# Attention of a hybrid decoder block in blocks of two steps instead of single steps with a lag of three

**Profiler page.** How to read it: one execution, slowest core, us unless ns; L and a number is a source line. 1 busy time by engine, 2 the same in 40 slices (tenths; PEclk the granted TensorE clock), 3 DMA queues, 4 the chain that set the end, 5 groups by cost and what they waited for, 6 DMA issues and landing times.

```text
span 437.9 us, 7316 instructions
## 1 busy us (share of the span) xinstructions
PE 417.7 (95%) x2768; PEld 339.7 (78%) x2768; DVE 283.0 (65%) x641; ACT 200.8 (46%) x394; POOL 170.5 (39%) x93
## 2 busy tenths in 40 slices
PE   5898999999999999969999999999999999999994
PEld 5686888898778777737777778888888888888994
DVE  3779997899999998987898952071071171170544
ACT  6744577824234667696467432222222222231433
POOL 0354242443369501244241354454454454454430
PEclk9999999999999999979999999999999999999999
DMA  8996946534841254100101113934333333333105
GB/s 286 146 250 175 164 144 191 159 82 123 257 96 49 49 99 145 49 1 3 48 4 47 49 49 103 330 80 110 99 86 106 97 88 104 98 96 97 48 1 192
DMA packets 71746, 48.19 MB, mean 110 GB/s; under 512 B 20368, under 2 KB 67104, under 8 KB 71712
## 3 DMA queue, kind: packets, MB, share of 16 engines
q1 hardware_dynamic: 71408, 47.39, 41.7%
q10 hardware_dynamic: 304, 0.33, 0.2%
HBM read 43.20 MB, written 4.19 MB: 108 GB/s over the span
## 4 chain that ended last, share of the span: by engine, by line
PE 62%; DVE 22%; ACT 6%; SPq 3%; issue 3%; DMA 2%; POOL 1%; POOLq 1%; DVEq 0%; ACTq 0%
PE bank L1063 17%; PE bank L1065 16%; PE bank L1064 16%; DVE bank L1471 5%; DVE X L1471 5%; PE bank L1366 4%; PE bank L1345 3%; PE bank L1327 3%; DMA raw<-in_w_in 2%; DVE s5p L1471 1%; PE bank L1358 1%; ACT w_hi L786 1%; ACT z L1006 1%; DVE X L1691 1%; DVE prob L1815 1%
## 5 line engine op out<-in xcount | busy, mean ns | idle before, releaser
L737 POOL TENSOR_TENSOR w_lo<-raw,w_hi 128x1024 fp32r<-128x1024 f32 (+3 forms) x56 | 134.3, 2398 | 192.5 <-ACT w_hi L786 160.0
L1063 PE MATMUL bank<-hT_lo,w_hi 128*128 128x512 f32 x288 | 115.0, 399 | 2.9 <-DVE CT L1601 1.8
L1065 PE MATMUL bank<-hT_hi,w_hi 128*128 128x512 f32 x288 | 112.3, 390 | 0.0
L1064 PE MATMUL bank<-hT_hi,w_lo 128*128 128x512 f32 x288 | 112.2, 390 | 0.0
L786 ACT ACTIVATE w_hi<-raw 128x1024 fp32r<-128x1024 f32 (+2 forms) x56 | 58.4, 1043 | 72.9 <-PE bank L1065 71.9
L1063 PEld LDWEIGHTS bank<-hT_lo,w_hi 128*128 128x128 f32 x288 | 54.1, 188 | 16.5 <-issue 5.7
L1065 PEld LDWEIGHTS bank<-hT_hi,w_hi 128*128 128x128 f32 x288 | 54.1, 188 | 11.5
L1064 PEld LDWEIGHTS bank<-hT_hi,w_lo 128*128 128x128 f32 x288 | 54.1, 188 | 10.4
L993 ACT ACTIVATE prob<-prob,nmax 128x128 f32<-128x128 f32 (+2 forms) x64 | 35.3, 553 | 25.3 <-DVE nmax L1815 25.3
L1022 ACT ACTIVATE tmp<-bank 128x512 f32<-128x512 f32 x16 | 9.6, 597 | 59.6 <-PE bank L1065 57.2
L1884 DVE SCALAR_TENSOR_TENSOR tmp<-tmp,bank 128x512 f32<-128x512 f32 x8 | 5.5, 688 | 44.6 <-ACT tmp L1022 44.6
(11 more groups left out here) (252 smaller groups left out, 766.4 us busy)
## 6 DMA issues: line engine op xcount, KB each, us to landing
raw<-in_w_in SPq DMA_DIRECT2D x28, 512.0 KB, 3.8
raw<-in_w_in SPq DMA_DIRECT2D x16, 256.0 KB, 3.8
raw<-in_w_out SPq DMA_DIRECT2D x8, 512.0 KB, 3.7
x_sb<-in_x SPq DMA_DIRECT2D x4, 512.0 KB, 5.0
raw<-in_w_proj_s SPq DMA_DIRECT2D x4, 512.0 KB, 3.5
raw<-in_w_proj_nsa SPq DMA_DIRECT2D x8, 256.0 KB, 3.9
r_sb<-in_x SPq DMA_DIRECT2D x1, 2048.0 KB, 8.7
out<-r_sb SPq DMA_DIRECT2D x7, 256.0 KB, 2.3
```

Of the source, the lines that this page charges most:

```text
L737: nc.gpsimd.tensor_tensor(lo, whole, hi.bitcast(F32), ALU.subtract).then_inc(lo_done, 1)
L1063: nc.tensor.matmul(dst, w[0], x[1], start=first, stop=False, skip_group_check=True)
L1064: nc.tensor.matmul(dst, w[1], x[0], start=False, stop=False, skip_group_check=True)
L1065: return nc.tensor.matmul(dst, w[0], x[0], start=False, stop=last, skip_group_check=True)
```

**Old kernel.**

| | us |
|---|---|
| time, median of 3 (lowest to highest) | 439.96 (439.51 to 440.15) |
| the profiled execution: its time | 439.65 |
| its span, first to last instruction | 437.9 |
| TensorE busy | 417.7 (95%) |
| VectorE busy | 283.0 (65%) |
| ScalarE busy | 200.8 (46%) |
| GpSimd busy | 170.5 (39%) |
| VectorE, normalising (line 1838), 24 steps | 25.6 |
| TensorE idle before dense passes (line 1063), until VectorE drained CT | 1.8 |
| TensorE idle before the Y products (line 1296), until ScalarE had copied Y_sb | 1.1 |

**Reference program.**

```python
h = rmsnorm(x, norm_g)                               # x: 512 x 1024, float32
q, kc, vc, ksl, vsl, kwi, vwi, gl, gate_nsa, u, gate_s5, mg = split(h @ w_in)
...
o = g0*attn(q, k_cmp, v_cmp) + g1*attn(rope(q), ksl, vsl) + g2*attn(rope(q), kwi, vwi)   # 8 heads of 64, 2 groups
branch_a = (o * silu(gate_nsa)) @ w_proj_nsa
y = s5_scan(u, ...) + d*u
z = gelu(y)
branch_b = (z * sigmoid(z @ w_glu + b_glu) * silu(gate_s5)) @ w_proj_s5
merged = sigmoid(mg_a)*branch_a + sigmoid(mg_b)*branch_b
out = rmsnorm(x + merged @ w_out, final_g)
```

**Patch.** The loop over single steps becomes a loop over 14 blocks of two steps, on TensorE, ScalarE and VectorE alike. In block k TensorE transposes step 2k - 3, makes the scores of 2k and 2k + 1, multiplies the values of 2k - 4 and 2k - 3, transposes 2k - 2 and then works on a dense piece (`LATE`; at the end also `EARLY`). VectorE masks two steps in a row, normalises 2k - 1, copies, multiplies and rounds the outputs of a pair of heads, and normalises 2k; the D term, the GELU and the rounding of z stand in blocks 2 to 5. Several products before the attention use other PSUM banks.

```diff
-FILL = dict(gn1=(0, 4), gn2=(6, 9), glu0=(12, 13), glu1=(15, 16), gn3=(18, 20), glu2=(22, 23), glu3=(24, 25),
-            MB0=(26, 27))
-FILL_BANK = dict(glu3=0, MB0=1)
-
-
-def fill_pieces():
-
-    at = {}
-    for job, (s0, s1) in FILL.items():
-        n = 4 if job[:3] == "glu" else KT
-        cuts = [n * k // (s1 - s0 + 1) for k in range(s1 - s0 + 2)]
-        for k in range(s1 - s0 + 1):
-            at[s0 + k] = (job, cuts[k], cuts[k + 1])
-    return at
-
-
-D_TERM_AT, GELU_AT, Z_SPLIT_AT = (5, 6), (7,), (8, 9)
-BOTH_COPIES = (4, 5, 6)
-LAG = 3
+NBLK = 14
+
+
+LATE = {0: ("gn1", 0, 3), 1: ("gn1", 3, 6), 2: ("gn1", 6, 8), 3: ("gn2", 0, 2), 4: ("gn2", 2, 5), 5: ("gn2", 5, 8),
+        6: ("glu0", 0, 4), 7: ("glu1", 0, 4), 8: ("gn3", 0, 4), 9: ("gn3", 4, 8), 10: ("glu2", 0, 4), 11: ("glu3", 0, 4),
+        12: ("MB0", 3, 5)}
+EARLY = {12: ("MB0", 0, 3), 13: ("MB0", 5, 8)}
+FILL_BANK = dict(MB0=1)
+
+
+def ends_in(k):
+
+    return [job for at in (EARLY, LATE) for job, _, last in [at.get(k, (None, 0, 0))]
+            if job and last == (4 if job[:3] == "glu" else KT)]
+
+
+D_TERM_AT, GELU_AT, Z_SPLIT_AT = (2, 3), (3,), (4, 5)
+BOTH_COPIES = (5, 6, 7)
...
-    use("q0", 3, 2)
-    use("q1", 4, 2)
-    use("WT0", 0)
-    use("WT1", 1)
+    use("q0", 0, 2)
+    use("q1", 1, 2)
+    use("WT0", 3)
+    use("WT1", 4)
...
-        use(f"Y{m}", (0, 5, 6, 7)[m % 4])
+        use(f"Y{m}", (0, 5, 6, 7, 2, 3, 6, 7)[m])
...
-            for s in range(NS + LAG + 1):
-                w = s - LAG
-                if s == LAG - 1:
+            def exponentials(s):
+                for g in range(GROUPS):
+                    wait_drained(ac, f"S{g}_{s}")
+                    for k, (i, c) in enumerate(tile_offsets(steps[s][2])):
+                        pi = prob[:, s % 4, g, c:c + P * (i + 1)]
+                        nc.scalar.activation(pi, pi, ACT.Exp, scale=-1.0, bias=nmax[:, s % 4, g, k:k + 1],
+                                             accum_out=den[:, s % 4, g, k:k + 1]).then_inc(e_done, 1)
+
+            for k in range(NBLK):
+                if k == 0:
                     for g in range(GROUPS):
                         evacuate(f"PET{g}", peT[:, g].rearrange("p i q -> p (i q)"), bk(f"PET{g}")[:, :])
-                if 0 <= w < NS and w not in BOTH_COPIES:
-                    copy_probs(w)
-                if s < NS:
-                    for g in range(GROUPS):
-                        wait_drained(ac, f"S{g}_{s}")
-                        for k, (i, c) in enumerate(tile_offsets(steps[s][2])):
-                            pi = prob[:, s % 4, g, c:c + P * (i + 1)]
-                            nc.scalar.activation(pi, pi, ACT.Exp, scale=-1.0, bias=nmax[:, s % 4, g, k:k + 1],
-                                                 accum_out=den[:, s % 4, g, k:k + 1]).then_inc(e_done, 1)
-                if s == 3:
+                if k >= 2 and 2 * k - 3 not in BOTH_COPIES:
+                    copy_probs(2 * k - 3)
+                if 2 * k < NS:
+                    exponentials(2 * k)
+                    exponentials(2 * k + 1)
+                if 1 <= k and 2 * k - 2 < NS and 2 * k - 2 not in BOTH_COPIES:
+                    copy_probs(2 * k - 2)
+                if k == 1:
                     for g in range(GROUPS):
                         wait_fill(ac, f"PET{g}")
                     query_hi(1)
-                if s in (9, 10):
+                if k == 4:
                     wait_drained(ac, f"S1_{5}")
-                    query_hi(s - 7)
-                if s in GELU_AT:
-
-                    for t in tiles_at(s, GELU_AT):
+                    query_hi(2)
+                if k == 5:
+                    query_hi(3)
+                if k in GELU_AT:
+
+                    for t in tiles_at(k, GELU_AT):
                         ac.wait_ge(yd_done, t + 1)
                         nc.scalar.activation(z[:, t, :].rearrange("p (m j s) -> p s j m", s=CH, j=RUN),
                                              yT[:, t, :].rearrange("p (s j m) -> p s j m", j=RUN, m=NRUN),
                                              ACT.Gelu_apprx_tanh).then_inc(z_done, 1)
-                if s in pieces and s == FILL[pieces[s][0]][1] and pieces[s][0] != "MB0":
-                    fill_part(pieces[s][0])
+                for job in ends_in(k):
+                    if job != "MB0":
+                        fill_part(job)
...
-            for s in range(NS + LAG + 1):
-                w = s - LAG
-                if s < NS:
-                    scores(s)
-                if s == LAG - 1:
+            def dense_piece(job, k0, k1):
+                kind, t = job[:-1], int(job[-1])
+                if kind == "MB":
+                    channel_major(job, f"mgb{t}", kts=(k0, k1))
+                elif kind == "glu":
+                    pe.wait_ge(z_split, 4)
+                    half_block(job, f"glu{t // 2}", (z_hi, z_lo), P * (t % 2), (k0, k1))
+                else:
+                    channel_major(job, job, kts=(k0, k1))
+
+            for k in range(NBLK):
+                if k >= 2:
+                    transposes(2 * k - 3)
+                if k in EARLY:
+                    dense_piece(*EARLY[k])
+                if 2 * k < NS:
+                    scores(2 * k)
+                    scores(2 * k + 1)
+                if k == 0:
                     turned_compressed()
-                if 0 <= w < NS:
-                    transposes(w)
-                values_first = s in pieces and pieces[s][1] == 0 and s - 1 in pieces
-                if values_first and w >= 1:
-                    weighted_values(w - 1)
-                if s in pieces:
-                    job, k0, k1 = pieces[s]
-                    kind, t = job[:-1], int(job[-1])
-                    if kind == "MB":
-                        channel_major(job, f"mgb{t}", kts=(k0, k1))
-                    elif kind == "glu":
-                        pe.wait_ge(z_split, 4)
-                        half_block(job, f"glu{t // 2}", (z_hi, z_lo), P * (t % 2), (k0, k1))
-                    else:
-                        channel_major(job, job, kts=(k0, k1))
-                if w >= 1 and not values_first:
-                    weighted_values(w - 1)
+                if k >= 2:
+                    weighted_values(2 * k - 4)
+                    weighted_values(2 * k - 3)
+                if 1 <= k and 2 * k - 2 < NS:
+                    transposes(2 * k - 2)
+                if k in LATE:
+                    dense_piece(*LATE[k])
 
             for dp in range(4):
                 if dp == 0:
...
-            for s in range(NS + LAG + 1):
-                w = s - LAG
-                pair_ends = s >= 10 and s % 6 == 4
-                if pair_ends:
-                    gate_pair((s - 10) // 6)
-                if 0 <= w < NS:
-                    copy_probs(w)
-                if pair_ends:
-                    pair_high((s - 10) // 6)
-                if s - 1 in pieces and s - 1 == FILL[pieces[s - 1][0]][1] and pieces[s - 1][0] != "MB0":
-                    fill_part(fills, pieces[s - 1][0])
-                    fills += 1
-                if s < NS:
-                    if s >= 4:
-                        wait_fill(ve, f"PT1_{s - 4}")
-                    for g in range(GROUPS):
-                        masked(s, g)
-                if 1 <= s <= NS:
-                    normalise(s - 1)
-                if s in D_TERM_AT:
+            def masked_step(s):
+                if s >= 4:
+                    wait_fill(ve, f"PT1_{s - 4}")
+                for g in range(GROUPS):
+                    masked(s, g)
+
+            for k in range(NBLK):
+                if k > 0:
+                    for job in ends_in(k - 1):
+                        fill_part(fills, job)
+                        fills += 1
+                if k >= 2:
+                    copy_probs(2 * k - 3)
+                if 2 * k < NS:
+                    masked_step(2 * k)
+                    masked_step(2 * k + 1)
+                if 1 <= k <= NS // 2:
+                    normalise(2 * k - 1)
+                if 1 <= k and 2 * k - 2 < NS:
+                    copy_probs(2 * k - 2)
+                if k >= 4 and k % 3 == 1:
+                    gate_pair((k - 4) // 3)
+                    pair_high((k - 4) // 3)
+                if 2 * k < NS:
+                    normalise(2 * k)
+                if k in D_TERM_AT:
 
                     ve.wait_ge(y_in, 16)
-                    for t in tiles_at(s, D_TERM_AT):
+                    for t in tiles_at(k, D_TERM_AT):
                         V.scalar_tensor_tensor(out=yT[:, t, :], in0=u_perm[:, t].rearrange("p s k -> p (s k)"),
                                                scalar=d_col[:, t:t + 1], in1=yT[:, t, :], op0=MUL, op1=ADD)\
                          .then_inc(yd_done, 1)
-                if s in Z_SPLIT_AT:
-                    for t in tiles_at(s, Z_SPLIT_AT):
+                if k in Z_SPLIT_AT:
+                    for t in tiles_at(k, Z_SPLIT_AT):
```

(45 more changed lines are left out.)

**Predicted.** The prediction took TensorE to bound the kernel, busy through nearly all of the attention. With the holes at net zero, 440 - 2.5 (seams) - 1.5 (banks) gave 436.0 us, range 431.0 to 440.5.

**After the run.** New time over old: 1.0045, so close to no change.

| | before | after |
|---|---|---|
| time, median of 6 (lowest to highest), us | 439.74 (439.45 to 440.15) | 441.76 (440.45 to 442.21) |
| ratio to before (95% interval) | | 1.0045 (1.0032 to 1.0057) |
| profiled execution: time / span, us | 439.65 / 437.9 | 442.21 / 440.4 |

The kernel became slower by about 2 us (0.45% by the ratio); the forecast was 436.0, in a range that ended at 440.5. These lines of the page of after are the busy times and, in 40 equal slices, the busy tenths of TensorE and its granted clock. Inside the attention TensorE is now short in the slices that begin at 154, 187, 198 and 242 us, and the clock in those at 154 and 198 us; in before the clock was low in one slice, at 186 us.

A forecast was written before the change was run, and what follows sets the result against it.

The forecast's parts named there:

- The old hole is removed: Before the second head pair's bank: TensorE's 4.16 us wait for VectorE's gate product goes, with an estimated 2 us of low clock.
- A new hole opens at step 12: Scores of step 12 wait for the third query's low half; start near 200 us, a hole of about 4 us.
- The 196: VectorE's last rounding ends near 196 us, behind two more maskings (1.16 us each), two normalisations (1.07 each), copies and gate product (2).
- the two holes cancel: In the attention: the new hole of about 4 us, with its clock loss, eats the removed one, net zero.
- Fewer seams between kinds of matmul, 2.5 us: Scores runs: two steps in one run halve the slower first pairs, about 0.2 us per block, 2.5 us in all.
- free banks, 1.5 us: New banks free the q and Y products of waits for CT (1.8 us) and Y_sb (1.1 us); 1.5 us counted.
- The strongest way to the other side: VectorE idles in the shorter pipeline, step 12 slips 4 us further, low clock lasts longer: 442 us; slower overall got 0.16.

**Why the kernel became slower, and where the prediction failed.**

**The main cause** is the order of work on VectorE and GpSimd ahead of the scores of step 12. The change puts the last rounding of the S5 branch's z behind two more steps on VectorE, and GpSimd makes the third query's low half only behind z's. TensorE stands 4.87 us for it, then works 6 us at 1.2 GHz. With the query's low half placed ahead of z's last one on GpSimd, and nothing else touched, the changed kernel takes 435.43 us, 0.9913 (0.9895 to 0.9931) of before, instead of 1.0045. From the other side, the kernel before with only the rounding two steps later takes 448.41 us against 439.15 (ratio 1.0207, 1.0190 to 1.0224).

**A second cause** was not foreseen at all: the turning of the compressed probabilities stands right behind the first two scores and waits 2.23 us for a bank that VectorE frees. It also holds up the exponentials and, through the later scores, VectorE. With it put behind the first dense piece, the time falls from 441.76 to 439.32 us, by 1.9 us if each is taken against the kernel before beside it. The two gains don't add: both edits together take 435.87 us, as much as the first alone, at a lower granted clock.

Point by point:

- *The old hole is removed* (in before TensorE waits 4.16 us, until 193.24 us, for the gate product of the first head pair). Right, but it was priced wrongly, at 4.16 us and 2 us of low clock. With the gate product moved alone in the kernel before, the time stays (ratio 0.9998, 0.9987 to 1.0010): in the profiled execution 4.26 us of idle time appear further on, 1.85 of them at step 12 (that execution, at 437.74 us, had no low clock there; the other nine had a lower mean clock, like the kernel before). VectorE, GpSimd and the query's low half set that stretch, and the hole was only where their lateness first showed.
- *A new hole opens at step 12.* Right in place and mechanism. The start was forecast near 200 us and came at 202.09, since the rounding ended at 198.05 instead of 196 us. The 196 was added up from 6.5 us of work on VectorE without saying from where; counted from the end of the rounding in before, 192.59 us, they end at 199.05. With the compressed probabilities turned later it ends at 195.82 and step 12 starts at 199.90: the 2 us of difference came from the early hole.
- *So the two holes cancel, each with its clock loss: net zero.* This is the step that failed. It compared the starts of step 12, about 200 and 199.53 us. At that moment the kernel before has its low clock behind it, and TensorE stood for part of that time anyway; the changed one has it ahead, all of it in work. These are lines of before, from a table by stage (length, busy us of PE, PEld, DVE, ACT, POOL, granted clock, DMA):

```profile
191.00:193.00 2.00, 0.00 (x0) 0.00 (x0) 1.96 (x6) 2.00 (x6) 0.34 (x1) 0.50 0.00 0
193.00:197.00 4.00, 3.76 (x22) 2.20 (x22) 3.96 (x15) 3.14 (x10) 2.35 (x2) 0.50 0.01 2
198.00:200.00 2.00, 2.00 (x18) 1.47 (x20) 1.49 (x6) 0.92 (x2) 0.49 (x1) 1.00 0.00 0
```

  From the start of step 12 to the dense piece of that block the changed kernel needs 209.05 - 202.09 = 6.96 us; the same work takes 204.59 - 200.70 = 3.89 us at 2.4 GHz, when all of z is rounded in block 4. The first line is of after, the other two of that run:

```profile
209.05 0.48 PE L1065 MATMUL bank<-z_lo,w_hi 128*128 128x512 f32 x1
```

```profile
200.70 0.50 PE L1329 MATMUL bank<-k_hi,qr_lo 64*128 64x512 f32 x2 [1.53 <-POOL qr_lo L687]
...
204.59 0.48 PE L1065 MATMUL bank<-z_lo,w_hi 128*128 128x512 f32 x1
```

  That is 3.1 us that the sum left out, beside the 1.9 to 2.4 us of the early hole. Together they are, by estimate, 5.0 to 5.5 of the 5.8 us between forecast and result. The sum also took off all 4 us of its gains after it had set the two starts equal, though what is gained ahead of step 12 counts only if step 12 then starts sooner. In the profiled executions the span from the start of step 12 to the end is 238.4 us before and 238.3 after, although the changed kernel has made the transposes of step 9 (1.06 us) by then: what was gained behind step 12 went into the low clock and later waits.
- *Fewer seams between kinds of matmul, 2.5 us, and free banks, 1.5 us* (a seam is the extra time of the first matmuls of a run). The way was right. In the changed kernel a run of scores that follows another saves the seam: its first pair takes 175.39 - 175.33 = 0.06 us, where the same pair alone took 0.16 in before. The lines are of after, then of before:

```profile
175.33 0.22 PE L1329 MATMUL bank<-k_hi,qr_lo 64*128 64x128 f32 x2
175.39 0.28 PE L1329 MATMUL bank<-kr_lo,q_hi_mid 64*128 64x128 f32 x2
```

```profile
175.35 0.33 PE L1327 MATMUL bank<-k_hi,qr_lo 64*128 64x128 f32 x2
175.51 0.27 PE L1327 MATMUL bank<-kr_lo,q_hi_mid 64*128 64x128 f32 x2
```

  Counted in the two traces between 146 and 266 us: the waits of TensorE rose from 5.55 to 10.31 us, and the low clock cost about 2.1 us before (4.41 us from 193.24 us on, against 2.33 us for the same work at 2.4 GHz with the gate product moved alone) and 4.55 after (3.1 and, early on, 3.70 against 2.25 us). That is 7.2 us more, while the profiled time rose by only 2.56. So about 4.6 us were gained in the work itself, an estimate by difference and not a run. The banks gave less than forecast: the first scores start at 153.00 instead of 153.89 us.
- *The strongest way to the other side* was step 12 slipping 4 us further under a longer low clock, for 442 us. The time came out there, at 441.76 us, but partly by luck: step 12 slipped 2.1 us further than forecast, the low clock around it lasted no longer than in before (about 202 to 209 us, against 191 to 198) but fell on work, and the early hole, which this rival doesn't have, brought the rest.

What still holds TensorE up with the query moved ahead is, besides the early hole, a second kind of wait. GpSimd's subtractions are released by VectorE's normalisations, and at these places of the new order VectorE's next instructions work from SBUF alone. In the changed kernel the product of z with its gate, 0.69 us at 213.53 us, takes 2.74 us while GpSimd subtracts a weight's high half, and TensorE then stands 1.26 us at 247 us (timeline of after):

```profile
213.53 0.69 DVE L1483 SCALAR_TENSOR_TENSOR z<-z,sg_s 128x512 f32<-128x512 f32 x1
...
243.96 2.84 POOL L731 TENSOR_TENSOR w_lo<-raw,w_hi 128x1024 fp32r<-128x1024 f32 x1 [9.17 <-DVE prob L1844]
...
244.61 2.74 DVE L1483 SCALAR_TENSOR_TENSOR z<-z,sg_s 128x512 f32<-128x512 f32 x1
...
248.33 0.87 PE L1368 MATMUL bank<-probT,v_tok 128*64 128x256 f32 x8 [1.26 <-DVE probT L1830]
```

The Trainium skill, "SBUF — State Buffer", section "Who interferes with whom", says that VectorE and GpSimd share a pair of SBUF ports under an exclusive lock, and that a VectorE instruction with two SBUF inputs contends with a GpSimd instruction that reads SBUF. The trace agrees as far as it goes, for a product with a scalar factor and both inputs in SBUF: it ends at 247.35 us, 0.55 us after GpSimd's 246.80. No run here moved GpSimd's work away to show it.

**What to carry to other kernels.**

When a change moves work on an in-order engine, follow every low half, copy or flag that stands behind that work to the matmul that reads it, through each engine's own order; here one GpSimd instruction in the wrong place cost 5.8 us, more than the estimated 4.6 us that the new order saved. Don't price a hole by its length: ask which engine is late there, and whether the next wait stands right behind. When two holes are compared at one moment of the program, add what the granted clock will still cost behind each, and don't count again what was gained ahead of it.

**What the runs showed of the hardware.**

The same early hole of 2.23 us was followed by the low clock in one profiled execution and not in another: granted 0.57 in 157 to 161 us in the changed kernel, 1.00 in the one with the query's low half moved, whose work up to there is the same. This is the line of the latter, in the table by stage:

```profile
157.00:161.00 4.00, 4.00 (x29) 3.25 (x27) 2.96 (x15) 3.50 (x11) 0.00 (x0) 1.00 0.81 139
```

So a hole of that size may or may not be followed by 1.45 us of slower work (three k-tiles of the gate product took 3.70 or 2.25 us). The changed kernel's six times spread over 1.8 us and follow the granted clock averaged over the span: 440.45 us at 0.989, 441.05 and 441.37 us at 0.987, 442.15 to 442.21 us at 0.985. That the early hole is what differs between them fits this, but only one of the six was profiled.
